# One merged input, norm, projection and gates stage, halved expert transfers, and reordered norms in the output gate tiles

### What does this kernel compute?

```python
# first layer, 544 tokens: norm, projection, causal convolution, gates
xn = x * lax.rsqrt(jnp.mean(x * x, axis=-1, keepdims=True) + NORM_EPS) * gain
proj = xn @ w_in                       # 1024 x (3072 qkv + 1024 z + 8 a + 8 b)
conv = jax.nn.silu(conv4(qkv))         # 4 taps along the tokens
q, k = l2_norm(q), l2_norm(k)          # 8 heads of 128 each
beta = jax.nn.sigmoid(b)
g = -jnp.exp(a_log) * jax.nn.softplus(a + dt_bias)
G = jnp.cumsum(g, axis=-1)             # inside chunks of 64 tokens
# used later as silu(z), exp(G), exp(g_last - G), exp(g_last)

# both mixtures of experts
h = silu(einsum('nd,edf->nef', x2, w_gate)) * einsum('nd,edf->nef', x2, w_up)   # f = 256
y = einsum('nef,efd->nd', h * combine[..., None], w_down)

# second layer: the compressed branch needs the mean of every 32 rows of all cached pages
m = past_cmp.reshape(B, L // 32, 32, 2, KVH, HD).mean(axis=2)
```

### What does the change do?

The stages for loading, norm and gates are gone; their work is in the projection stage. x comes in eight slices on two queues, squares are added on VectorE before one product with ones, and the first weights are asked for at the start. The 16 gate columns are computed with the weights as the stationary operand, turned, and processed between the first convolution tiles; the sigmoid is an exponential, an addition and a reciprocal. The z tiles get 3, 3, 2, 2, 2, 2, 2 and 0 norms, VectorE multiplies by a tile's norms before it sums the tile's pages, and pages come 8 with each of the first seven z tiles. The page sums are stored inside the stage. Gate and up weights are stored and moved as two halves of the features, each 1 MB, with a semaphore and a wait each. The diff is cut: left out are the removed stages, helpers that only wrap code of before (`evict`, `silu`, `conv_taps`), and most of the gates' small operations, which are those of before.

```diff
-PAGES_CONV, PAGES_Z, PAGES_NSA = 5, 7, 4
+PAGES_CONV, PAGES_Z, PAGES_NSA = 5, 8, 4
+Z_PAGE_TILES = HEADS - 1
 PAGES_CONV_END = PAGES_CONV * CONV_TILES
-PAGES_EARLY = PAGES_CONV_END + PAGES_Z * HEADS
...
+PAGES_EARLY = PAGES_CONV_END + PAGES_Z * Z_PAGE_TILES
+NORMS_BEHIND = (3, 3, 2, 2, 2, 2, 2, 0)
...
+                sp.dma_start(g.gains[:, :], g.d["gains"]).then_inc(gains_in, 16)
+                for k in range(KT // 2):
+                    sp.dma_start(g.xT[:, k, :], g.d["x"][:, k, :]).then_inc(x_in[k], 16)
+                sp.dma_start(g.const_sets["consts"][:, :], g.d["consts"]).then_inc(consts_in, 16)
+                sp.dma_start(w_ab[:, :, :], g.d["gdn_w_ab"]).then_inc(gates_in, 16)
+                sp.dma_start(rows[:, :, :], g.d["gdn_rows"]).then_inc(gates_in, 16)
+                for s in range(2):
+                    sp.dma_start(w[s][:, :, :], g.d["gdn_w"][s]).then_inc(loaded[s], 16)
+                sp.dma_start(g.page_table[:, :], g.d["page_table"]).then_inc(pages_in, 16)
...
-                for s in range(2):
-                    sp.dma_start(w[s][:, :, :], g.d["gdn_w"][s]).then_inc(loaded[s], 16)
+                sp.dma_start(g.const_sets["gdn_consts"][:, :], g.d["gdn_consts"]).then_inc(gdn_consts_in, 16)
...
+                    if 2 * i + s < Z_PAGE_TILES:
+                        pages.load(sp, s, rounds + i, PAGES_CONV_END + (2 * i + s) * PAGES_Z, PAGES_Z)
...
+                    last = rounds + (Z_PAGE_TILES - 1 - s) // 2
+                    sp.wait_ge(pages.dve_s[s].sem, pages.dve_s[s].past("summed", last))
+                sp.dma_start(g.d["first_sums"], g.first_sums[:, :, :]).then_inc(stored, 16)
+                sp.wait_ge(stored, 32)
...
+                pe.wait_ge(consts_in, 16)
+                pe.wait_ge(x_gathered, KT - 2)
+                for a in range(2):
+                    pe.matmul(total[1][:, a, 0:HALF], g.const("ones"), squares[:, a * HALF:(a + 1) * HALF],
+                              start=True, stop=False)
+                pe.wait_ge(x_squared, KT)
+                for a in range(2):
+                    mm = pe.matmul(total[1][:, a, 0:HALF], g.const("ones"), sq[(KT - 1) % 2][:, a * HALF:(a + 1) * HALF],
+                                   start=False, stop=True)
+                mm.then_inc(x_summed, 1)
+                pe.wait_ge(gates_in, 32)
+                for k in range(KT):
+                    pe.wait_ge(x_normed, k + 1)
+                    for half in range(2):
+                        mm = pe.matmul(total[0][0:2 * HEADS, half, 0:HALF], w_ab[:, k, :],
+                                       g.hT[:, k, half * HALF:(half + 1) * HALF], start=(k == 0), stop=(k == KT - 1))
+                mm.then_inc(*pe_g.done("ab"))
+                conv_product(0, 0)
+                pe.wait_ge(dve_g.sem, dve_g.past("rows"))
+                for t, n in enumerate(rows_of):
+                    mm = pe.transpose(turned[0:n, t, :], ab_rows[:, t * P:t * P + n],
+                                      g.const("ident", 2 * HEADS)[:, 0:2 * HEADS])
+                mm.then_inc(*pe_g.done("turned"))
+                conv_product(1, 0)
+                pe.wait_ge(gdn_consts_in, 16)
+                pe.wait_ge(dve_g.sem, dve_g.past("by batch"))
...
+                pe.matmul(batches, g.const("ones", NEW), by_batch[:, :, :].rearrange("s b h -> s (b h)"),
+                          start=True, stop=True).then_inc(*pe_g.done("sums"))
+
+                with pe.Fori(1, rounds) as i:
...
+                for k in range(KT // 2, KT):
+                    act.dma_start(g.xT[:, k, :], g.d["x"][:, k, :]).then_inc(x_in[k], 16)
+                act.preload_act_table_set(EXP_LN_SET)
+                for s in range(2):
+                    act_s[s].credit(act)
+                for k in range(KT):
+                    act.wait_ge(x_in[k], 16)
+                    if k >= 3:
+                        act.wait_ge(x_gathered, k - 2)
+                    out = squares if k == 0 else sq[k % 2]
+                    act.activation(out[:, :], g.xT[:, k, :], ACT.Square).then_inc(x_squared, 1)
+                act.wait_ge(x_summed, 1)
+                act.activation(halves(rms[:, :]), total[1][:, :, 0:HALF], ACT.Ln, bias=g.eps[:, 0:1], scale=1.0 / D_MODEL
+                               ).then_inc(x_logged, 1)
+                act.wait_ge(x_logged, 1)
+                act.activation(rms[:, :], rms[:, :], ACT.Exp, scale=-0.5).then_inc(x_inverted, 1)
+                act.wait_ge(gates_in, 32)
+                act.activation(decay[:, :], rows[:, 0, :], ACT.Exp).then_inc(*act_g.done("rate"))
+                act.wait_ge(cleared, 2)
+
...
+                evict(0, 0)
+                act.wait_ge(dve_g.sem, dve_g.past("magnitude"))
+                act.activation(mag[:, :, :], mag[:, :, :], ACT.Exp, scale=-1.0).then_inc(*act_g.done("exp"))
+                act.wait_ge(act_g.sem, act_g.past("exp"))
+                act.activation(mag[:, :, :], mag[:, :, :], ACT.Ln, bias=1.0).then_inc(*act_g.done("log"))
+                act.activation(g.beta[:, :, :], ab[:, :, HEADS:], ACT.Exp, scale=-1.0).then_inc(*act_g.done("beta"))
+                evict(1, 0)
...
+                def logs(norms):
+
+                    for n in norms:
+                        act.wait_ge(summed, n + 1)
+                        if n >= 2:
+                            act.wait_ge(normed, n - 1)
+                        act.activation(halves(norm[n % 2][:, :]), total[n % 2][:, :, 0:HALF], ACT.Ln,
+                                       bias=g.eps[:, 0:1]).then_inc(logged, 1)
+                    for n in norms:
+                        act.wait_ge(logged, n + 1)
+                        act.activation(norm[n % 2][:, :], norm[n % 2][:, :], ACT.Exp, scale=-0.5
+                                       ).then_inc(rooted, 1)
                 for i in range(z_rounds):
                     for s in range(2):
-                        for n in norms_after(i, s):
+                        behind = norms_behind(2 * i + s)
+                        for n in behind:
                             if n >= 2:
                                 act.wait_ge(summed, n - 1)
...
-                        for n in norms_after(i, s):
...
+                        logs(behind[0:2])
+                        logs(behind[2:])
...
+                for k in range(1, KT - 1):
+                    dve.wait_ge(x_squared, k + 1)
+                    if k >= 2:
+                        dve.wait_ge(x_gathered, k - 1)
+                    dve.tensor_tensor(squares[:, :], squares[:, :], sq[k % 2][:, :], ALU.add).then_inc(x_gathered, 1)
+                dve.wait_ge(gains_in, 16)
+                dve.wait_ge(x_inverted, 1)
+                for k in range(KT):
+                    dve.scalar_tensor_tensor(out=g.hT[:, k, :], in0=g.xT[:, k, :],
+                                             scalar=g.gains[:, LN_MIX + k:LN_MIX + k + 1], in1=rms[:, :],
+                                             op0=ALU.mult, op1=ALU.mult).then_inc(x_normed, 1)
...
+                def gate_values():
+                    dve.wait_ge(pe_g.sem, pe_g.past("ab"))
+                    dve.tensor_copy(halves(ab_rows[:, :]), total[0][0:2 * HEADS, :, 0:HALF]).then_inc(*dve_g.done("rows"))
+                    dve.wait_ge(dve_g.sem, dve_g.past("clear"))
+                    dve.wait_ge(pe_g.sem, pe_g.past("turned"))
+                    dve.tensor_copy(ab[:, 0:TILES, :], turned[:, 0:TILES, :]).then_inc(*dve_g.done("copy"))
+                    dve.tensor_copy(ab[0:NEW, TILES, :], turned[0:NEW, TILES, :]).then_inc(*dve_g.done("copy new"))
...
+                    dve.wait_ge(act_g.sem, act_g.past("beta"))
+                    dve.tensor_scalar(g.beta[:, :, :], g.beta[:, :, :], 1.0, None, ALU.add).then_inc(*dve_g.done("beta below"))
+                    dve.wait_ge(dve_g.sem, dve_g.past("beta below"))
+                    dve.reciprocal(g.beta[:, :, :], g.beta[:, :, :]).then_inc(*dve_g.done("beta"))
...
+                gate_values()
+                conv_taps(0, 0)
+                conv_sums(0, 0)
+                conv_taps(1, 0)
+                gate_sums()
+                conv_sums(1, 0)
...
                 for i in range(z_rounds):
                     for s in range(2):
-                        pages.sum(dve, s, PAGES_CONV_END + (2 * i + s) * PAGES_Z, PAGES_Z,
-                                  rounds * PAGES_CONV + (i + 1) * PAGES_Z)
-                        for n in norms_after(i, s):
+                        z = 2 * i + s
+                        for n in norms_behind(z):
                             dve.wait_ge(rooted, n + 1)
                             dve.tensor_tensor(g.qkv[:, n, :], g.qkv[:, n, :], norm[n % 2][:, :], ALU.mult
                                               ).then_inc(normed, 1)
+                        if z < Z_PAGE_TILES:
+                            pages.sum(dve, s, PAGES_CONV_END + z * PAGES_Z, PAGES_Z, rounds * PAGES_CONV + (i + 1) * PAGES_Z)
...
-        self.gu = st.sb(f"gu{s}", [P, KT, 2 * FF])
```

(126 more changed lines are left out.)

208 lines of the change are left out of this document (49 added, 159 removed).

### Where does the old version spend its time?

The page is one execution under the profiler, slowest core; times in us unless marked ns, Lnnn a source line. Parts: engine busy times, 40 slices in busy tenths (PEclk is TensorE's granted clock), DMA queues, the critical chain, the costliest instruction groups (busy, mean ns, idle before and its releaser), DMA issues. The chain is left out here.

```text
span 1948.5 us, 34675 instructions
## 1 busy us (share of the span) xinstructions
PE 1598.5 (82%) x12815; PEld 1163.3 (60%) x12815; DVE 775.8 (40%) x1826; ACT 498.5 (26%) x1251; POOL 210.1 (11%) x309
## 2 busy tenths in 40 slices
PE   4999997788869899778699888886757679798875
PEld 3888876677747655444588665653434457555543
DVE  1888762356641411111223346665554421311113
ACT  2111482123210211111221116775211110211110
POOL 0010001211210231111200000000000001311110
PEclk8999995888869999999799979998777889899987
DMA  3777774410015779996456450004898937699995
GB/s 129 247 252 253 263 235 166 137 48 5 5 47 218 313 323 423 423 424 262 167 184 206 162 209 1 2 1 152 292 362 309 354 153 302 231 423 425 423 418 191
DMA packets 130920, 445.19 MB, mean 228 GB/s; under 512 B 22033, under 2 KB 27666, under 8 KB 112722
## 3 DMA queue, kind: packets, MB, share of 16 engines
q1 hardware_dynamic: 114562, 423.05, 57.4%
q0 software_dynamic: 11008, 17.89, 2.5%
q10 hardware_dynamic: 5200, 2.23, 0.4%
HBM read 426.97 MB, written 44.42 MB: 242 GB/s over the span
## 5 line engine op out<-in xcount | busy, mean ns | idle before, releaser
L447 PE MATMUL proj_acc<-h_gdn,proj_w 128*128 128x272 f32 x1024 | 238.3, 395 | 13.7 <-DMA proj_w<-in_gdn_w 13.7
L447 PEld LDWEIGHTS proj_acc<-h_gdn,proj_w 128*128 128x128 f32 x1024 | 196.0, 192 | 54.9 <-DMA proj_w<-in_gdn_w 14.2
L2038 PE MATMUL moe_acc<-moe_weights_gu,mix 128*64 128x256 f32 x1024 | 130.6, 419 | 27.2 <-DMA moe_weights_gu<-in_w_gate_up 24.3
L2407 PE MATMUL nfront_acc<-mix,nfront_w 128*128 128x272 f32 x640 | 151.9, 397 | 0.0
L2407 PEld LDWEIGHTS nfront_acc<-mix,nfront_w 128*128 128x128 f32 x640 | 122.8, 193 | 26.1 <-issue 0.4
L2038 PE MATMUL moe_acc<-moe_weights_gu,moe_room 128*64 128x256 f32 x1024 | 118.9, 392 | 17.4 <-issue 17.4
L2038 PEld LDWEIGHTS moe_acc<-moe_weights_gu,mix 128*64 128x64 f32 x1024 | 86.9, 152 | 75.8 <-issue 49.7
L2038 PEld LDWEIGHTS moe_acc<-moe_weights_gu,moe_room 128*64 128x64 f32 x1024 | 83.6, 142 | 58.4 <-issue 30.5
L301 DVE TENSOR_REDUCE first_sums<-proj_raw 128x2560 f32 (+1 forms) x32 | 98.6, 3080 | 29.1 <-DMA proj_raw<-in_cmp_pool 29.1
L301 DVE TENSOR_REDUCE nsa_past_c<-nfront_raw 128x64 f32<-128x2048 f32 x20 | 45.7, 2286 | 121.2 <-DMA nfront_raw<-in_cmp_pool 121.2
L2835 ACT ACTIVATE patt_p<-patt_p,patt_neg_max 128x512 f32<-128x512 f32 (+3 forms) x128 | 70.3, 550 | 29.2 <-DVE patt_neg_max L2736 29.2
(11 more groups left out here) (546 smaller groups left out, 2683.1 us busy)
## 6 DMA issues: line engine op xcount, KB each, us to landing
moe_weights_gu<-in_w_gate_up SPq DMA_DIRECT2D x64, 2048.0 KB, 28.2
moe_weights_down<-in_w_down SPq DMA_DIRECT2D x64, 1024.0 KB, 30.1
ring_rest_kv<-in_slc_pool SPq DMA_DIRECT2D x184, 256.0 KB, 4.9
proj_raw<-in_cmp_pool SPq DMA_DIRECT2D x176, 256.0 KB, 3.7
nfront_raw<-in_cmp_pool SPq DMA_DIRECT2D x80, 256.0 KB, 3.2
ring_kv_first<-in_slc_pool SPq DMA_DIRECT2D x72, 256.0 KB, 4.7
proj_w<-in_gdn_w SPq DMA_DIRECT2D x32, 512.0 KB, 4.2
nfront_w<-in_nsa_w SPq DMA_DIRECT2D x20, 512.0 KB, 3.2
```

The costliest lines, as they stand in the source:

```text
L447: mm = pe.matmul(acc[s][:, a, 0:HALF], w[s][:, k, :], g.hT[:, k, a * HALF:(a + 1) * HALF], start=(k == 0), stop=(k == KT - 1))
L2038: mm = pe.matmul(gu_bank[m][H, 0:FF], ln.xT[:, k, H], w.gu[:, k, m * FF:(m + 1) * FF], start=(k == 0), stop=(k == KT - 1))
L2407: mm = pe.matmul(acc[s][:, a, 0:HALF], w[s][:, k, :], g.hT[:, k, a * HALF:(a + 1) * HALF], start=(k == 0), stop=(k == KT - 1))
```

### How fast was the old version?

| quantity | value |
| --- | --- |
| median of 3 executions | 1951.88 us (1949.56 to 1951.9) |
| profiled execution | 1950.36 us |
| span in its trace | 1948.5 us |
| mean granted TensorE clock | 0.89 |
| TensorE busy | 1598.5 us, 82% |
| VectorE busy | 775.8 us, 40% |
| ScalarE busy | 498.5 us, 26% |
| transfers over the span | 242 GB/s |

### Faster or slower?

The edit saved 1.3% of the run time.

| quantity | before | after |
| --- | --- | --- |
| median of 4 executions each | 1951.89 us | 1925.66 us (1920.63 to 1930.52) |
| ratio | | 0.9868, 95% interval 0.9841 to 0.9895 |
| profiled execution, its span | 1950.36 us, 1948.5 us | 1926.43 us, 1924.6 us |
| first projection product | 37.1 us | 28.5 us |
| first convolution tile is done | 47.2 us | 36.2 us |

The kernel became 26 us faster.

A forecast was written before the change was run, and what follows sets the result against it. Bounds: a dependency chain at the start, then TensorE, and transfers in the mixture stages. Terms: 16.6 + 30 - 4 - 6 - 2 = 34.6 us; 1951.9 - 34.6 - 11 gives about 1906 us, range 1893 to 1921.

The forecast's parts named there:

- The gates' stage of 30 us replaced by 4 us of small products: Between projection and heads stage: removing the separate gates stage gains 30 us; about 24 small products inside the projection cost some 4 us.
- The first product at 20.5 us, a gain of 16.6 us: Kernel start: with sliced x and early weights, products start at about 20.5 us instead of 37.1 us, gaining 16.6 us.
- Three norms behind the first two tiles, 6 us: Output gate tiles: three norms on two buffers make TensorE wait for ScalarE and its table loads, about 6 us lost.
- the store of the page sums, 2 us: End of the output gate tiles: waiting for this store takes back the shorter tail's gain, about 2 us net loss.
- Mixture stages, 14 us, of which 11 counted: Both mixture stages, bound by transfers: halves start the first reload about 5 us earlier; twice 7 us, 11 counted.
- the way to the other side: Smaller transfers lower 419 GB/s by a tenth (+42 us), gate tiles stretch another 10 us: 1958 us; slower 0.03.
- The 2 us forecast for the last half: Each mixture stage: the last second half lands under the first half's product, gaining some 2 us.

### Why was the prediction right in direction and wrong in size?

Forecast were 1906 us; measured were 1925.7 us, against 1951.9 us before.

The main cause of the gain is that the small stages around the projection are gone. With the gates' work put back into a stage of its own, the rest of the change kept, the kernel took 1939.2 us, 0.35% under the kernel before: merging the gates alone is worth 14.8 us at the start of the heads stage (the stage behind this one), 13 to 16 us by the medians of the two kernels, and 19 to 20 us by the ratios, whose intervals leave some 6 us either way. In that kernel, where load, norm and projection are merged and no gate product is in the way, the last convolution product ended at 197.5 us instead of 215.7 us: 18.2 us from the merged start. This part is read from two traces; no run took it back alone. Against these 33 us stands a loss of the change itself: with two norms behind every output gate tile in place of 3, 3, 2, 2, 2, 2, 2 and 0, the kernel took 1911.7 us where the changed kernel took 1923.0 us on the same chip. The halved transfers add about 5 us.

The sum, 18 + 15 - 12 + 5 = 26 us, is what was measured. It is a weaker check than it looks: the first three terms are distances between marks of the traces and have to add up to the 20.6 us by which the heads stage begins earlier, and that the rest fits is in part luck, because the heads stage, with the same code, scatters by 8 us.

**The gates' stage of 30 us replaced by 4 us of small products: the step that failed most.** The 30 us were right: the stage ran from 294.6 to 324.6 us, and put back it took 31.2 us. The 4 us were not. Inside the projection the same work holds TensorE up for 15.5 us: the last convolution product ended at 213.0 us with it and at 197.5 us without it. So merging gained 15 us, not 26. For the products of the 16 gate columns, 7.3 us of the 15.5, the forecast had no term. A product with 16 columns of weights costs TensorE as much as one with 128, 229 ns from start to start at a granted clock of 1.00. There are 32 of them ahead of the first tile, which was done at 36.2 us instead of 28.9 us. The other 8 us are the transposes, the small products, which alone hold TensorE for 5.3 us, and the tile behind them, which took 10.2 us at a lower granted clock instead of 7.2 to 7.5 us. Against the kernel before, whose first tile also ran at a lower clock, the convolution tiles took 184.5 us (28.5 to 213.0 us) instead of 178.6 us (37.1 to 215.7 us), 5.9 us more for the 4 us forecast.

**The first product at 20.5 us, a gain of 16.6 us:** it started at 28.5 us (27.3 to 30.4 us in the six profiles with the gate columns' products ahead of it), and 8 of the missing 20 us show at this mark. The cause is again the gate columns, which fill TensorE from 19.4 to 28.5 us; without them the first product started at 19.5 us. The merged load and norm thus gave what was forecast, but by luck: the norm's last step on VectorE began at 18.4 us, not near 14 us, and ended at 24.1 us, 3.6 us later than the forecast had the first product start. This was made up because the products follow it slice by slice and need not wait for its end.

**Three norms behind the first two tiles, 6 us, and the store of the page sums, 2 us:** the mechanism was right, TensorE waits for ScalarE's logarithm, and its price was half of what it cost. From the end of the first gate tile's product to the end of the stage the time grew from 71.8 us (222.8 to 294.6 us) to 83.9 us (220.1 to 304.0 us), 12.1 us instead of 8. All of it lies in the two crowded tiles (14.4 and 15.9 us instead of 9.17 us each). The waits for the logarithm, 2.46 and 3.88 us, are each followed by a projection tile at a lower granted clock (8.20 and 9.18 us for 7.50 us), which I had left out, and the third norm's own products take their time too. The tail came out even, 7.6 us from the last product to the end of the stage both before and after: no norm is left behind the last product, but the stage now ends with the store. With two norms behind the last product as well, these ended at 290.4 us and the stage at 291.3 us, with the store. The Trainium skill, in "ScalarE: Activation LUTs", section "Table sets: the hidden batching unit", says that one set holds both the logarithm and the exponential. The trace agrees at the start of the stage, where that set is loaded ahead and no load stands between the two; in the gate tiles each has its own load of 1.28 us. Whether one load would shorten the waits was not tried.

**Mixture stages, 14 us, of which 11 counted:** about 5 us. That the first refill starts earlier was right, 3.7 us instead of 5 (5.9 instead of 9.6 us after the first product). But the stages are bound by the transfers, and these moved 418 to 420 GB/s in halves and 423 GB/s whole: over 190 us, 1% is 2 us given back. I had named a lower rate only as the way to the other side, at a tenth. The 2 us forecast for the last half were not measured apart. With whole transfers put back into the changed kernel the rates and stage times of before returned (334.2 and 330.9 us against means of 330.6 and 328.6 us with halves). The times of the whole kernel, 1923.9 us whole against 1925.7 and 1923.0 us in halves, do not show this, since it is within their scatter.

**VectorE's order, norms ahead of page sums:** I gave it no term of its own. With the order of before the kernel took 1922.6 us, the same within the intervals; its heads stage began 2.3 us earlier, because the last page sum and so the store came earlier.

### What carries over to other kernels?

Cost a product on TensorE by the columns that move through it, not by those of its weights: 16 columns of weights were as dear as 128 when the same 272 columns of tokens moved (229 ns each). When small work is moved from a stage of its own into a stream on TensorE, price all of it there: here 15.5 us came back of 31. When work is moved away from a tail, look first at what else ends there; here a store ended the stage, and emptying the last tile bought nothing while the crowded first tiles cost 11 to 12 us. When a stage is bound by transfers, an earlier start counts once (here 3.7 us), and a rate that is 1% lower counts over the whole stage (here 2 us).

### What did the runs show of the hardware that I had not expected?

The granted clock fell to 0.50 (1.2 GHz) with TensorE shown busy without a gap, in products of 8 columns (43.6 to 48.9 us), and the projection tile behind them took 10.2 us. In the gates stage of the kernel before it stayed at 0.50 through 80 products of 16 columns, with TensorE busy for 14.80 of 15 us (297 to 312 us). Behind waits of 2.5 and 3.9 us in a stream at 1.00 the next projection tile took 0.7 and 1.7 us longer.

The heads stage, the same code in every kernel here, took from 265.6 to 273.6 us from its first load to that of the next stage. A difference of a few microseconds between two traces is therefore read stage by stage. The longest of them had a mean granted clock of 0.80 and the shortest 0.82, so the clock goes with it; what sets it stays open.

With the gate and up weights in transfers of 1 MB the mixture stages moved 418 to 420 GB/s, with transfers of 2 MB 422 to 424 GB/s, both with the transfer engines fully busy and requests waiting (a median of 28 us from request to landing).
